# Two-part expert products in 512-column passes, with the halves added by a DMA and Gelu at reload

## The chip, the cores and the metric

One core of one Trainium2 chip runs the whole program as a single launch. The metric is the device time of one execution in microseconds (us); the runs shown give their median.

## The reference

A block of two layers with 256 tokens of width 1024 is followed by a second block (FFN, neighbourhood attention, short convolution) of the same size. The change lies in the expert network at the end of each layer of the first block. All is float32.

```python
q = (xblk @ w_query).reshape(B, TOKEN_BLOCK, N_PEER_HEADS, 2, SUBKEY_DIM)
s = jnp.einsum('bthpd,hpnd->bthpn', q, sub_keys).astype(jnp.float32)
vals, idx = lax.top_k(s, PEER_TOPK)
...
u = expert_u[eidx]
h = jnp.einsum('btd,bthkd->bthk', xblk, u)
act = jax.nn.gelu(h, approximate=False) * g
return jnp.einsum('bthk,bthkd->btd', act, expert_v[eidx])
```

There are 128 x 128 = 16384 experts; each token uses 16 of them for each of 8 heads.

## The kernel before

The program is written out engine by engine: each engine has its own instruction list and the order in it is fixed by hand. Engines wait for one another through named semaphores. PE is the matrix engine, DVE the vector engine, ACT the scalar engine; POOL and SP issue transfers.

**Two-part products.** Every float32 operand is split into a high part, rounded to the matrix engine's format, and a low part, the remainder. A weight unit is 128 x 1024 (512 KB). SP loads it into a ring of four (`raw`). ACT copies it as the high part (`wh`, helper `hi`, L886, or `hi_whole`, L894, for a whole unit at once), DVE subtracts that from the original to get the low part (`wl`, `lo`, L1496, or `lo_whole`, L1537). `wh` and `wl` are rings of four half units. PE then multiplies high by high, high by low and low by high; low by low is left out. PE frees each half unit with the semaphore `halves_free`.

**First expert products** (`expert_u.l`, l = 0, 1; 128 units). The kernel computes the products of all tokens with all experts instead of gathering them. Unit u holds 128 experts; its eight contraction blocks are multiplied with the activations XH (high) and XL (low), 256 columns each. The loop on PE calls `tile` (L2779), which issues three passes of 256 columns per block through `three` (L2771). PSUM banks 4 and 5 alternate. ACT evacuates each unit with Gelu into one of two buffers `HS` (L1270; the last two units go to `routed`), POOL stores that to `h_spill` in DRAM (L791), and ACT waits before a buffer is used again for the store of two units earlier (`h_stored`). PE may begin a unit when the bank's last evacuation is done (`group_free`).

In the same units DVE does other work between its `lo` calls. In units 0 to 59, here called the search, it finds each token's best experts; ACT helps with an Exp after units 22 and 50 (`EXP_AT`). In units 60 to 123, here called the gates, four tokens per unit get their gate matrix: DVE builds one-hot matrices, ACT scales them by the weights (L1255), PE multiplies them (`spread_choices`, L3181), and two units later ACT copies out the low half (L1260, 512 columns) and DVE adds the high half into `gates` in the large buffer `arena`.

**Second expert products** (`expert_v.l`, 128 units). SP reloads h of unit j into one of four buffers `HV` (L697, `load_h`), after DVE has used the buffer's last content. In SP's list the reload stands between the weight loads. DVE multiplies it by the gates (`gated`, L2241), ACT makes the high part of that row (`row_highs`, L1238), DVE the low part (`row_lows`, L2249), and PE adds the unit's products into four banks (L2888 to L2890). Further weights for later layers (folds) are worked off by DVE in some of these units.

An existing helper, so far used in the query stage and others (L2795 to L2798), makes the same product with wider passes. Its third operand `pair[2]` is a view in which the 256 high and the 256 low columns of one contraction block lie side by side:

```python
def merged_passes(out, n, a, b, pair, kt):
    high, both = pair[0][:, kt, :], pair[2][:, kt, :]
    if kt < KT - 1:
        pe.matmul(out, wh[:, n % 4, a:b], both, start=kt == 0, stop=False, skip_group_check=True)
        return pe.matmul(out[:, 0:T], wl[:, n % 4, a:b], high, start=False, stop=False, skip_group_check=True)
    pe.matmul(out[:, 0:T], wl[:, n % 4, a:b], high, start=False, stop=False, skip_group_check=True)
    return pe.matmul(out, wh[:, n % 4, a:b], both, start=False, stop=True, skip_group_check=True)
```

The bank then holds two halves of 256 columns, whose sum is the product.

## Time and profile before

| | |
|---|---|
| median of 3 runs | 3425.05 us (3424.61 to 3427.47) |
| the profiled execution, its own time | 3429.86 us |
| its span in the profile | 3428.1 us |
| busy: PE / DVE / ACT / POOL | 98% / 86% / 61% / 6% of the span |
| DMA | 799 MB, mean 233 GB/s |

The page gives each engine's busy time over the span and in 40 slices, the granted clock, the transfers by queue, the chain of work that ended last, and the costliest groups of instructions. A group's line has the code line, the engine, the operation, what it writes and reads, how often, its busy time, the mean length of one, and the idle time before it with what ended it. Instructions of one engine overlap in the records (a new one begins before the last one's end is recorded), so the distance from start to start is often shorter than the length of one, and a busy engine need not be the one that sets the pace. A timeline has start, duration, engine, line, operation, names.

### The profile page before, as it was taken

The numbers are of one execution on the slowest core, as the hardware profiler recorded it, in microseconds if no ns is written. First come the engines' busy times: TensorE is split into PE (matmuls) and PEld (weight loads), VectorE is DVE, ScalarE is ACT, GpSimd is POOL, SyncE is SP. The second block draws the span as 40 slices with busy tenths as digits, with TensorE's granted clock in tenths as the row PEclk, the third lists the DMA queues.
The fourth block names the chain that finished last, engine by engine and source line by source line (L and its number), as shares of the span: only waits on it lengthen the run. The fifth ranks groups of instructions, "written<-read, shape, count | busy, mean of one in ns | idle before, by whom it ended". The sixth has DMA issues, their size and how long they took to land.

```text
span 3428.1 us, 62993 instructions
## 1 busy us (share of the span) xinstructions
PE 3373.6 (98%) x21598; PEld 3025.5 (88%) x21598; DVE 2962.8 (86%) x6340; ACT 2091.5 (61%) x4401; POOL 211.1 (6%) x373
## 2 busy tenths in 40 slices
PE   9999999999999999999999999999999999999998
PEld 6989999988888988999998788999988788889887
DVE  7886989989988886999998988888887888888877
ACT  5554569975555664559985555545454755656655
POOL 0000111100000000111110000000001000000000
PEclk9999999999999999999999999999999999999999
DMA  8676665678886747665667777786766188686574
GB/s 322 199 238 235 226 217 193 193 260 288 278 295 213 260 170 266 226 228 196 193 226 266 267 272 241 247 267 221 264 233 228 52 270 269 227 267 222 201 238 153
DMA packets 250728, 798.99 MB, mean 233 GB/s; under 512 B 31472, under 2 KB 64240, under 8 KB 250368
## 3 DMA queue, kind: packets, MB, share of 16 engines
q1 hardware_dynamic: 230832, 738.82, 64.4%
q0 software_dynamic: 19664, 57.37, 4.8%
q8 instruction: 109, 1.79, 0.2%
q14 instruction: 123, 1.01, 0.1%
HBM read 759.87 MB, written 36.20 MB: 232 GB/s over the span
## 4 chain that ended last, share of the span: by engine, by line
PE 85%; DVE 9%; DMA 3%; ACT 2%; issue 1%; SPq 0%; DVEq 0%; ACTq 0%
PE bank L2773 12%; PE bank L2775 12%; PE bank L2774 12%; PE bank L2795 9%; PE bank L2888 8%; PE bank L2890 8%; PE bank L2889 8%; PE bank L2796 4%; DVE wl L1496 2%; DMA raw<-stream 2%; PE bank L3181 2%; PE bank L2798 1%; ACT wh L886 1%; DVE raw L1530 1%; PE bank L3164 1%
## 5 line engine op out<-in xcount | busy, mean ns | idle before, releaser
L886 ACT ACTIVATE wh<-raw 128x512 fp32r<-128x512 f32 x1916 | 1165.6, 630 | 786.3 <-PE bank L2890 350.6
L1496 DVE TENSOR_TENSOR wl<-raw,wh 128x512 fp32r<-128x512 f32 x1900 | 1257.9, 689 | 320.4 <-ACT wh L886 310.9
L2773 PE MATMUL bank<-XHL,wh 128*128 128x256 f32 x3104 | 887.9, 286 | 8.3 <-DVE wl L1496 3.9
L2775 PE MATMUL bank<-XHL,wl 128*128 128x256 f32 x3104 | 878.1, 283 | 0.0
L2774 PE MATMUL bank<-XHL,wh 128*128 128x256 f32 x3104 | 877.8, 283 | 0.0
L2773 PEld LDWEIGHTS bank<-XHL,wh 128*128 128x128 f32 x3104 | 593.0, 191 | 21.5 <-DVE wl L1496 5.9
L2774 PEld LDWEIGHTS bank<-XHL,wh 128*128 128x128 f32 x3104 | 593.5, 191 | 0.7
L2775 PEld LDWEIGHTS bank<-XHL,wl 128*128 128x128 f32 x3104 | 593.5, 191 | 0.0
L2888 PE MATMUL bank<-wh,AH 128*128 128x512 f32 x1464 | 574.4, 392 | 3.8 <-DVE wl L1496 0.9
L2889 PE MATMUL bank<-wl,AH 128*128 128x512 f32 x1464 | 570.5, 390 | 0.0
L2890 PE MATMUL bank<-wh,AL 128*128 128x512 f32 x1464 | 570.1, 389 | 0.0
L2795 PE MATMUL bank<-XHL,wh 128*128 128x512 f32 x1372 | 493.9, 399 | 3.5 <-DVE XHL L1676 1.9
L2796 PE MATMUL bank<-XHL,wl 128*128 128x256 f32 x1372 | 384.9, 281 | 0.0
L2888 PEld LDWEIGHTS bank<-wh,AH 128*128 128x128 f32 x1464 | 274.9, 188 | 70.6 <-DVE wl L1496 12.5
L2890 PEld LDWEIGHTS bank<-wh,AL 128*128 128x128 f32 x1464 | 274.8, 188 | 58.5
L2889 PEld LDWEIGHTS bank<-wl,AH 128*128 128x128 f32 x1464 | 275.1, 188 | 54.3
L2795 PEld LDWEIGHTS bank<-XHL,wh 128*128 128x128 f32 x1372 | 258.0, 188 | 63.7 <-issue 4.9
L2796 PEld LDWEIGHTS bank<-XHL,wl 128*128 128x128 f32 x1372 | 259.1, 189 | 7.5
L1270 ACT ACTIVATE side<-bank 128x256 f32<-128x256 f32 x252 | 96.7, 385 | 177.9 <-PE bank L2775 165.7
L791 POOL DMA_DIRECT2D h_spill<-side x252 | 136.9, 543 | 973.2 <-ACT side L1270 962.3
L1255 ACT ACTIVATE by_weight<-side,arena 128x128 fp32r<-128x128 f32 x512 | 162.9, 393 | 0.0
L2241 DVE TENSOR_TENSOR side<-side,arena 128x256 f32<-128x256 f32 x256 | 159.2, 622 | 0.1
(353 smaller groups left out, 4882.9 us busy)
## 6 DMA issues: line engine op xcount, KB each, us to landing
raw<-stream SPq DMA_DIRECT2D x1316, 512.0 KB, 4.4
side<-h_spill SPq DMA_DIRECT2D x256, 128.0 KB, 4.6
h_spill<-side POOLq DMA_DIRECT2D x252, 128.0 KB, 3.6
arena<-stream SPq DMA_DIRECT2D x24, 512.0 KB, 15.1
arena<-norm_rows POOLq DMA_DIRECT2D x40, 128.0 KB, 4.6
arena<-rpb POOLq DMA_DIRECT2D x16, 256.0 KB, 6.0
arena<-gate_spill POOLq DMA_DIRECT2D x10, 256.0 KB, 4.9
X<-x_t SPq DMA_DIRECT2D x2, 512.0 KB, 5.4
```

The source lines that it names most:

```text
L886: act.activation(wh[:, n % 4, :], raw[:, q % 4, HALF * half:HALF * (half + 1)], ACT.Copy).then_inc(hi_ready, 1)
L1255: last = act.activation(by_weight[b % 2][:, n, part, :], unweighted[:, n * P:(n + 1) * P], ACT.Copy, scale=weight_parts[part][:, t:t + 1])
L1496: tt_op(wl[:, n % 4, :], raw[:, q % 4, HALF * half:HALF * (half + 1)], wh[:, n % 4, :].bitcast(F32), SUB).then_inc(lo_ready, 1)
L2241: tt_op(AP_[:, j % 2, :].unsqueeze(2), HV[:, j % 4, :].unsqueeze(2), gates[:, :, bass.ds(j, 1)], MUL).then_inc(gate_done, 1)
L2773: pe.matmul(out, wh[:, n % 4, a:b], moving_h, start=start, stop=False, skip_group_check=check)
L2774: pe.matmul(out, wh[:, n % 4, a:b], moving_l, start=False, stop=False, skip_group_check=check)
L2775: return pe.matmul(out, wl[:, n % 4, a:b], moving_h, start=False, stop=stop, skip_group_check=check)
L2795: pe.matmul(out, wh[:, n % 4, a:b], both, start=kt == 0, stop=False, skip_group_check=True)
L2796: return pe.matmul(out[:, 0:T], wl[:, n % 4, a:b], high, start=False, stop=False, skip_group_check=True)
L2888: pe.matmul(out, high, wh[:, n % 4, :], start=first, stop=False)
L2889: pe.matmul(out, high, wl[:, n % 4, :], start=False, stop=False)
L2890: last = pe.matmul(out, low, wh[:, n % 4, :], start=False, stop=final)
```

## The change

In units 4 to 116 of the first expert products (`JOINED`, 113 of 128 in each layer) PE calls `merged_tile`, which issues `merged_passes` per block, in place of `tile`. ACT evacuates the bank's 512 columns with a plain copy into one of four slots at the end of `arena`, waiting for the addition of the unit that last used the slot. POOL stores the slot's first 256 columns to `h_spill`; when that has landed (`high_stored`), it issues a transfer that adds the second 256 columns to the same place in DRAM, after the next unit's store. Gelu is applied by ACT in the second products, in place on the reloaded buffer, two units ahead of the row's use, and DVE's `gated` waits for it (`h_ready`). ACT takes up the Gelu table again once, after the second Exp. The other units are as before.

```diff
--- before.py
+++ after.py
@@ -412,6 +412,8 @@
     CANDIDATES = 4 * TOPK + 4 * (TOPK - 4)
     DECODE, DECODED = 25088, 25088 + 5 * P
 
+    JOINED = range(4, 117)
+    JOINED_AT, JOINED_SLOTS = 30208, 4
     CTX, BIAS, X2, TAB2, RMS2 = 0, 2048, 10240, 14336, 16128
     QT, KTL, KTC, TMP, VNAT = 16384, 18432, 22528, 26624, 28672
     ZSQ = VNAT
@@ -554,6 +556,8 @@
     lows_copied = sem("lows_copied")
     h_stored = [sem(f"h_stored{i}") for i in range(2)]
     h_loaded = [sem(f"h_loaded{i}") for i in range(4)]
+    high_stored = [sem(f"high_stored{i}") for i in range(2)]
+    h_ready = sem("h_ready")
     gate_done = sem("gate_done")
     ctx_staged = [sem(f"ctx_staged{i}") for i in range(2)]
     row_high = sem("row_high")
@@ -608,6 +612,15 @@
 
         return routed[:, u - LATE_H, :] if u >= LATE_H else HS[:, u % 2, :]
 
+    def joined_view(u, a=0, b=2 * T):
+
+        at = JOINED_AT + 2 * T * (u % JOINED_SLOTS)
+        return arena[:, at + a:at + b]
+
+    def joined_upto(l, u):
+
+        return sum(v % 2 == u % 2 and (v <= u or n < l) for n in range(l + 1) for v in JOINED)
+
     WHOLE_UNITS = range(GATES_FROM + 2, GATES_FROM + BATCHES)
 
 
@@ -786,9 +799,21 @@
                     .then_inc(c_stored, 16)
                 pool.wait_ge(c_stored, 48)
             U = stages[f"expert_u.{l}"]
+            def add_low(u):
+
+                pool.wait_ge(high_stored[u % 2], 16 * joined_upto(l, u))
+                pool.dma_start(h_spill[u, :, :], joined_view(u, T, 2 * T), accum_op=ALU.add).then_inc(h_stored[u % 2], 16)
+
             for u in range(KEYS):
                 pool.wait_ge(group_free, 2 + U.g + u + 1)
-                pool.dma_start(h_spill[u, :, :], h_view(u)).then_inc(h_stored[u % 2], 16)
+                if u in JOINED:
+                    pool.dma_start(h_spill[u, :, :], joined_view(u, 0, T)).then_inc(high_stored[u % 2], 16)
+                    if u - 1 in JOINED:
+                        add_low(u - 1)
+                    if u + 1 not in JOINED:
+                        add_low(u)
+                else:
+                    pool.dma_start(h_spill[u, :, :], h_view(u)).then_inc(h_stored[u % 2], 16)
             pool.wait_ge(onehots_free, 2 + BATCHES * (l + 1))
             for n, after in ((0, 2), (1, 5), (2, 30)) if l else ((2, 1), (0, 4), (1, 7)):
                 pool.wait_ge(halves_free, SLOTS + 2 * (stages[f"expert_v.{l}"].s + after))
@@ -1257,28 +1282,42 @@
                     last.then_inc(weighted_ready, 1)
                 for b in batches_of(u - 2):
                     act.wait_ge(onehots_free, 2 + first + b + 1)
+                    if (b + 1) * HOT > JOINED_AT:
+                        for v in JOINED[-2:]:
+                            act.wait_ge(h_stored[v % 2], 16 * (KEYS // 2 * l + v // 2 + 1))
                     act.activation(A(b * HOT, HOT).rearrange("p (t w) -> p t w", w=P), gate_halves(b)[:, :, 1, :],
                                    ACT.Copy).then_inc(lows_copied, 1)
                 group_done(U, u)
-                if u >= LATE_H:
+                if u in JOINED:
+                    if u - JOINED_SLOTS in JOINED:
+                        act.wait_ge(h_stored[u % 2], 16 * (KEYS // 2 * l + (u - JOINED_SLOTS) // 2 + 1))
+                elif u >= LATE_H:
                     act.wait_ge(unweighted_ready, first + BATCHES)
                     act.wait_ge(onehots_ready, first + BATCHES)
                 elif l or u >= 2:
                     act.wait_ge(h_stored[u % 2], 16 * (KEYS // 2 * l + u // 2))
                 if u - 1 in EXP_AT:
                     hi(U, u + 2)
-                act.activation(h_view(u), banks[4 + (U.g + u) % 2][:, 0:T], ACT.Gelu).then_inc(group_free, 1)
+                if u in JOINED:
+                    act.activation(joined_view(u), banks[4 + (U.g + u) % 2][:, :], ACT.Copy).then_inc(group_free, 1)
+                else:
+                    act.activation(h_view(u), banks[4 + (U.g + u) % 2][:, 0:T], ACT.Gelu).then_inc(group_free, 1)
                 if u in EXP_AT:
                     hi(U, u + 2)
                     act.wait_ge(top_shifted, seen("top_shifted"))
                     w = A(CHOICES + 384 * EXP_AT.index(u) + 256, P)
                     act.activation(w, w, ACT.Exp).then_inc(top_exp, 1)
+                    if u == EXP_AT[-1]:
+                        take_table(ACT.Gelu)
 
             hi(V, 1)
             row_highs(1)
             for j in range(2, KEYS):
                 hi(V, j)
                 row_highs(j)
+                if j + 2 in JOINED:
+                    act.wait_ge(h_loaded[(j + 2) % 4], 16 * (KEYS // 4 * l + (j + 2) // 4 + 1))
+                    act.activation(HV[:, (j + 2) % 4, :], HV[:, (j + 2) % 4, :], ACT.Gelu).then_inc(h_ready, 1)
                 k = ctx_tile_at(j, 1) if l else None
                 if k is not None:
                     if k == 0:
@@ -2237,7 +2276,10 @@
 
             def gated(j):
 
-                dve.wait_ge(h_loaded[j % 4], 16 * (KEYS // 4 * l + j // 4 + 1))
+                if j in JOINED:
+                    dve.wait_ge(h_ready, len(JOINED) * l + j - JOINED.start + 1)
+                else:
+                    dve.wait_ge(h_loaded[j % 4], 16 * (KEYS // 4 * l + j // 4 + 1))
                 tt_op(AP_[:, j % 2, :].unsqueeze(2), HV[:, j % 4, :].unsqueeze(2),
                       gates[:, :, bass.ds(j, 1)], MUL).then_inc(gate_done, 1)
 
@@ -3184,7 +3226,10 @@
 
             for u in range(KEYS):
                 pe.wait_ge(group_free, U.g + u + 1)
-                tile(U, u, 0, 0, banks[4 + (U.g + u) % 2][:, 0:T], first_pair)
+                if u in JOINED:
+                    merged_tile(U, u, 0, 0, banks[4 + (U.g + u) % 2][:, :], first_pair)
+                else:
+                    tile(U, u, 0, 0, banks[4 + (U.g + u) % 2][:, 0:T], first_pair)
                 if u == 0:
                     pe.wait_ge(route_evacuated, 8 * (l + 1))
                 if u == TURN_AT:
```

The engines' lists show where instructions now stand. First ACT in the gates, over two units (`by_weight` are the scaled one-hot matrices, `arena<-bank` from L1260 the low half of the gates, `wh<-raw` the next unit's high part). Before:

```order
L1255 ACTIVATE by_weight_52<-side,arena 128x128 x3
L1255 ACTIVATE by_weight_52<-side,routed 128x128 x2
L1260 ACTIVATE arena<-bank 128x512 [waits onehots_free]
L1270 ACTIVATE side<-bank 128x256 [waits h_stored0,halves_free]
L894 ACTIVATE wh<-raw 128x1024 [waits halves_free,raw_ready1]
L1255 ACTIVATE by_weight_53<-side,arena 128x128 [waits onehots_free,unweighted_ready]
```

With the change:

```order
L1280 ACTIVATE by_weight_52<-side,arena 128x128 x3
L1280 ACTIVATE by_weight_52<-side,routed 128x128 x2
L1288 ACTIVATE arena<-bank 128x512 [waits onehots_free]
L1302 ACTIVATE arena<-bank 128x512 [waits h_stored0,halves_free]
L919 ACTIVATE wh<-raw 128x1024 [waits halves_free,raw_ready1]
L1280 ACTIVATE by_weight_53<-side,arena 128x128 [waits onehots_free,unweighted_ready]
```

The evacuation of L1270 has become that of L1302, at the same place and twice as wide.

Then POOL's list around the end of the joined units in layer 0 (units 115 and 116, then 117 to 127). Before, one store per unit:

```order
L791 DMA h_spill<-side 128x256 [waits group_free,c_stored]
L791 DMA h_spill<-side 128x256 [waits group_free] x125
L791 DMA h_spill<-routed 128x256 [waits group_free] x2
L799 DMA c_kept<-c_spill 128x1024 [waits halves_free,onehots_free]
L799 DMA c_experts<-c_spill 128x1024 [waits halves_free]
```

With the change (L810 is the store, L805 the adding transfer, L816 the store of the other units):

```order
L810 DMA h_spill<-arena 128x256 [waits group_free]
L805 DMA h_spill<-arena 128x256 [waits high_stored0]
L810 DMA h_spill<-arena 128x256 [waits group_free]
L805 DMA h_spill<-arena 128x256 [waits high_stored1]
L805 DMA h_spill<-arena 128x256 [waits high_stored0]
L816 DMA h_spill<-side 128x256 [waits group_free] x9
L816 DMA h_spill<-routed 128x256 [waits group_free] x2
```

Each addition stands one store behind its own; the last one follows directly.

Last ACT in the second products, two units. Before:

```order
L886 ACTIVATE wh<-raw 128x512 [waits halves_free,raw_ready0]
L886 ACTIVATE wh<-raw 128x512 [waits halves_free]
L1238 ACTIVATE AH<-side 128x256 [waits halves_free,gate_done]
L886 ACTIVATE wh<-raw 128x512 [waits halves_free,raw_ready1]
L886 ACTIVATE wh<-raw 128x512 [waits halves_free]
L1238 ACTIVATE AH<-side 128x256 [waits halves_free,gate_done]
```

With the change:

```order
L911 ACTIVATE wh<-raw 128x512 [waits halves_free]
L1263 ACTIVATE AH<-side 128x256 [waits halves_free,gate_done]
L1320 ACTIVATE side<-side 128x256 [waits h_loaded2]
L911 ACTIVATE wh<-raw 128x512 [waits halves_free,raw_ready1]
L911 ACTIVATE wh<-raw 128x512 [waits halves_free]
L1263 ACTIVATE AH<-side 128x256 [waits halves_free,gate_done]
L1320 ACTIVATE side<-side 128x256 [waits h_loaded3]
```

The Gelu (L1320) stands behind the row's high part, ahead of the next weight copy, and waits for a reload.

## Rows read from the trace of the kernel before

**Rows 1.** The page: granted clock, 40 slices, in tenths

```profile
PEclk9999999999999999999999999999999999999999
```

**Rows 2.** Busy by stretch: search, gates (layer 0), second products (layer 1)

```profile
core 0: us, PE busy (x) PEld busy (x) DVE busy (x) ACT busy (x) POOL busy (x), PEclk, DMA share, GB/s
320.00:466.00 146.00, 145.46 (x1208) 145.12 (x1209) 144.57 (x576) 74.69 (x155) 27.16 (x51) 1.00 0.69 229
520.00:700.00 180.00, 180.00 (x1473) 177.40 (x1473) 180.00 (x343) 178.37 (x448) 28.57 (x53) 1.00 0.60 192
1800.00:2040.00 240.00, 238.24 (x1034) 192.30 (x1033) 215.87 (x404) 135.39 (x258) 1.60 (x3) 1.00 0.77 266
```

**Rows 3.** Line L1270, 331 to 473 us: duration, first and last start

```profile
L1270 ACT ACTIVATE side<-bank x49: 380/385/387, 332.4 to 471.1; 128x256 f32<-128x256 f32 x49
```

**Rows 4.** Line L2773, 400 to 420 us: first pass per block

```profile
L2773 PE MATMUL bank<-XHL,wh x56: 283/283/283, 399.9 to 419.7; 128*128 128x256 f32 x56
```

**Rows 5.** DVE's waits, 316 to 540 us: total, times, longest

```profile
DVE wl L1496 <- ACT wh L886: 10.6, 9, 3.1
```

**Rows 6.** Timeline of ACT in the gates: start, duration, instruction

```profile
601.41 0.39 ACT L1270 ACTIVATE side<-bank 128x256 f32<-128x256 f32 x1
601.69 1.05 ACT L894 ACTIVATE wh<-raw 128x1024 fp32r<-128x1024 f32 x1
...
604.40 0.58 ACT L1260 ACTIVATE arena<-bank 128x512 f32<-128x512 f32 x1
604.92 0.39 ACT L1270 ACTIVATE side<-bank 128x256 f32<-128x256 f32 x1
...
607.62 0.58 ACT L1260 ACTIVATE arena<-bank 128x512 f32<-128x512 f32 x1
608.27 0.39 ACT L1270 ACTIVATE side<-bank 128x256 f32<-128x256 f32 x1
```

**Rows 7.** ACT groups, 1800 to 2040 us: busy, mean ns, idle before

```profile
L886 ACT ACTIVATE wh<-raw 128x512 fp32r<-128x512 f32 x172 | 108.9, 635 | 104.8 <-PE bank L2890 81.5 <-DMA raw<-stream 22.8
L1238 ACT ACTIVATE AH<-side 128x256 fp32r<-128x256 f32 x86 | 34.7, 403 | 0.0
```

**Rows 8.** Timeline of PE in the query stage of layer 0

```profile
249.66 0.40 PE L2795 MATMUL bank<-XHL,wh 128*128 128x512 f32 x1
249.90 0.28 PE L2796 MATMUL bank<-XHL,wl 128*128 128x256 f32 x1
250.02 0.40 PE L2795 MATMUL bank<-XHL,wh 128*128 128x512 f32 x1
...
252.47 0.40 PE L2795 MATMUL bank<-XHL,wh 128*128 128x512 f32 x1
```

**Rows 9.** Line L1270 over the whole span: its table loads

```profile
L1270 ACT ACT_TABLE_LOAD  x4: 1283/1283/1283, 388.4 to 1526.8; - x4
```

**Rows 10.** Line L791, POOL's stores, 330 to 470 us

```profile
L791 POOL DMA_DIRECT2D h_spill<-side x48: 542/542/545, 330.2 to 466.0; - x48
...
DMA to landing us min/median/max: 2.4/3.8/5.2
```

**Rows 11.** Line L697, SP's reloads, 1800 to 2040 us

```profile
DMA to landing us min/median/max: 3.1/4.9/7.2
```

**Rows 12.** Timeline of SP in the second products of layer 1

```profile
1854.79 0.42 SPq L697 DMA_DIRECT2D side<-h_spill  x1
```

**Rows 13.** Line L697, 1854.7 to 1855.3 us: that reload's landing

```profile
DMA to landing us min/median/max: 6.1/6.1/6.1
```

**Rows 14.** Timeline of ACT in the second products of layer 1

```profile
1859.05 0.40 ACT L1238 ACTIVATE AH<-side 128x256 fp32r<-128x256 f32 x1
1859.92 0.63 ACT L886 ACTIVATE wh<-raw 128x512 fp32r<-128x512 f32 x1 [0.48 <-PE bank L2890]
```

**Rows 15.** DVE groups from 1800 to 2040 us

```profile
L1496 DVE TENSOR_TENSOR wl<-raw,wh 128x512 fp32r<-128x512 f32 x172 | 114.7, 690 | 24.1 <-ACT wh L886 23.4
```

## The prediction

> **What bounds the kernel now.** The change touches two stages of each of the two layers: the first expert products (128 units, L3185 to L3187) and the second ones, where their results are reloaded. I read the clock first: it is at its upper level, 2.4 GHz, in every slice [rows 1], so nothing below is a matter of clock. Then the busy time by stretch [rows 2], because one average hides three regimes.
>
> *Search* (units 0 to 59 of the first products; 320 to 466 us): PE is busy 145.46 of 146.00 us, DVE 144.57, ACT half of it. 49 evacuations start between 332.4 and 471.1 us [rows 3], a unit every 2.89 us. PE's first pass of a block starts 56 times from 399.9 to 419.7 us [rows 4]: 0.36 a block, 0.12 a pass, and eight blocks make 2.88. PE sets the pace. DVE, which searches and makes the low halves between, has only 1.43 us free (146.00 less 144.57). It gets air at the end: 10.6 us of waiting for ACT's high halves in all [rows 5].
>
> *Gates* (units 60 to 123; 520 to 700 us): DVE is busy 180.00 of 180 us, ACT 178.37, PE 180.00 [rows 2]. All three are full. One turn of two units on ACT lasts from the Gelu at 601.41 to that at 608.27, or 3.43 us a unit [rows 6].
>
> *Second products* (1800 to 2040 us): PE is busy 238.24 of 240, ACT 135.39, with 104.8 us idle before its weight copies [rows 2, 7].
>
> **The change part by part.** Durations come from the profiled execution of 3429.86 us (span 3428.1 and 1.8 around it); it lies 4.81 above the median of 3425.05, so the sum is taken from 3429.86 and 4.81 comes off.
>
> *Passes.* 113 of 128 units per layer (4 to 116) issue one 512-column and one 256-column pass per contraction block instead of three of 256. The columns stay 768. The query stage already works so: its wide pass starts at 249.66, the narrow one at 249.90, the next wide one at 250.02, and eight blocks after the first one stands 252.47 [rows 8]. That is 2.81 us a unit against 2.88, a gain of 0.07. For 53 units (4 to 56) this is 3.7 us a layer, if DVE follows. DVE's work is unchanged and its free 1.43 us [rows 2] covers only the part up to 466 us; the units behind, where it waits, add some 0.3. Between 1.7 and 3.7 I take 2.5, nearer the first, since DVE's row is the fuller one. **Two layers: -5.0 us** (bounds -3.4 and -7.4).
> The Trainium skill (TensorE: Matmul & The Clock Gate, Back-to-back issue gap) gives a gap of N/2.4 + 2.5 ns, so the wider pass saves only one 2.5 ns floor per block. By it the term would be an estimated -2.1 us at most (2.5 ns x 8 x 53 x 2). The rows start a 256-column pass every 120 ns [rows 4] where it says 109, so I keep the rows.
>
> *Evacuation.* In these units ACT copies 512 columns where it applied Gelu to 256. Before the gates it has room (74.69 busy of 146.00). In the gates it has almost none. The nearest row is the 512-column copy from the same memory that ACT already makes there, 0.58 us against 0.39 for the Gelu [rows 6]. Start to start the copy holds ACT 0.52 (604.40 to 604.92) and the Gelu 0.28 (601.41 to 601.69), so 0.24 more. ACT's only slack in a turn is the 0.65 at 607.62, 0.13 above the copy's 0.52, or 0.065 a unit. A unit grows by 0.24 - 0.065 = 0.175 us, to 3.605. About 55 units per layer have the full load (62 to 116): 9.6 us. The lower bound uses the durations, 0.19 - 0.065 = 0.125, or 6.9; the upper one lets no slack help, 0.24, or 13.2. PE's gain is worth nothing there, since DVE, full at 3.43, would not let a unit be shorter. **Two layers: +19.2 us** (13.8 to 26.4).
> The Exp in units 22 and 50 no longer throws Gelu's table out each time: two table loads of 1283 ns fewer per layer [rows 9], on ACT in the search, where it is half idle. Nothing; were that cover gone, 2.6 us a layer.
>
> *Spill by two transfers.* POOL stores the first half, waits until the previous unit's store has landed, and issues an adding transfer. A store takes 3.8 us to land and 0.54 of POOL [rows 10]; two issues fit in a unit, and the DMA engines, 0.60 to 0.69 busy [rows 2], get 128 KB more beside the unit's 640. No row shows an adding transfer. It must read what it adds to before it writes: the bounds are the store's 3.8 and a reload plus a store, 4.9 [rows 11] + 3.8 = 8.7. I take 4.8, nearer the store, because it is still one issue and one landing of the same 128 KB. Who waits? ACT, before copying unit u, needs the addition of u-4 landed. In the search that addition is issued once the store has landed, 0.58 + 3.8 = 4.4 after the copy began, and lands at 9.2; the slot is wanted at 4 x 2.81 = 11.2. Nothing waits up to a landing of 6.8. Behind the addition on POOL's queue stands the next store, wanted 2 x 2.81 + 0.58 = 6.2 after the same copy: not late.
> At unit 117 the wait is for unit 115, two units back: the addition is issued 3.60 + 0.58 + 0.54 = 4.7 after that copy and lands at 9.5, while ACT arrives at 7.2. It stands 2.3 us, with the next weight copy behind it on its queue and DVE and PE behind that. Unit 118 waits no longer than that delay. **Two layers: +4.6 us** (0 to 12, the upper end with 8.7).
>
> *Gelu at reload.* 113 Gelus of about 0.40 us (the row copy has the same shape [rows 7]) go to ACT in the second products, between the row copy and the next weight copy. There ACT stands idle 104.8 us over 86 units, 1.2 each: it fits. But the Gelu waits for the reload. SP issued one at 1854.79 and it landed 6.1 us later, at 1860.9 [rows 12, 13], 1.4 after ACT finished the row copy of 1859.05 (+0.40) that now comes before its Gelu, and ACT took its next weight copy at 1859.92 [rows 14]. That copy would move to about 1861.2, 1.3 late. The ring of four half units gives 1.4 x 3 = 4.1 us from the freed slot to the need, less 0.64 for the high copy [rows 7] and 0.69 for the low one [rows 15]: 2.7 in hand. So most of it is hidden, except where DVE is behind as well, in the folds. I take 1 us in layer 0 and 3 in layer 1, **+4.0 us** (0 to 8). DVE itself needs the value a row copy later and does not wait.
>
> Sum: -5.0 + 19.2 + 4.6 + 4.0 = +22.8. 3429.86 + 22.8 - 4.81 = **3448 us**. With the ends that go together, -7.4 + 13.8 to -3.4 + 26.4 + 12 + 8, it is 3431 to 3468.
>
> **The rivals.** *Slow addition*: the adding transfer takes 8.7 us. Then it lands 4.4 + 8.7 = 13.1 after the copy, and four slots allow a unit every 3.28 us in the search, 0.40 more than 2.88. Over 49 units (8 to 56) that is +19.6 instead of -2.5, and the wait at 117 grows by 3.9: 26 us a layer, 3500 us. For it: no row has such a transfer, and reloads reach 7.2 [rows 11]. Against: the limit of 6.8 leaves 3 us above a store. The Trainium skill (Collectives: The Full Stack, The bandwidth ceiling: the fold count and why AG ≠ RS ≠ AR) says an add on the way needs two source reads and runs at half a copy's rate. On the store's time this would be an estimated 7.6 us, above the 6.8; no run so far shows it.
>
> *Late reloads reach PE*: half of layer 1's 84 middle units lose half of the 1.3 us, 27 us instead of 4: 3471. Against it stands the 2.7 us in hand; for it, DVE's 215.87 busy of 240 [rows 2].
>
> *Faster*: PE alone sets the gates' pace, and DVE and ACT only look full because their rows overlap. Then the larger copy is hidden, units 60 to 116 also gain 0.07 (57 x 2 x 0.07 = 8.0), the search gains 7.4, and the additions land in time: 3429.86 - 15.4 - 4.81 = 3410. It decides at the unit's time in the gates: below 3.43 it is right. For it: PE's 180.00 of 180. Against: ACT's turn has 0.13 us of slack in 6.86.
>
> *Nothing to measure*: only the lower bound of the copy is paid (+13.8), the search gains all (-7.4), and the other two terms vanish: 3431, at the edge of the 0.2% (6.9 us) that a measurement of this kernel can tell from no change.
>
> **How the numbers follow.** The forecast has 0.68, slow addition 0.08, late reloads 0.09, faster 0.07, nothing to measure 0.08. The likeliest case gives 3448. The range 3428 to 3476 holds the forecast's own ends, nothing to measure and late reloads (3471), about 0.83; the two cases left out are 3410 and 3500. Faster by over 0.2% (under 3418): 0.07. Within 0.2%: 0.11, the case named and the forecast's lower tail. Slower: 0.82.
>
> **What would show it.** Right: a unit of the search near 2.83 us; a unit of the gates near 3.6 with ACT at 180 of 180 and DVE now waiting; ACT idle some 2 us at unit 117 for the spill; second products still near 2.8 us a unit (86 row copies in 240 us [rows 7]). Wrong: gates at 3.43 or less (ACT was not the bound); a search above 2.9 with ACT waiting for the spill (slow addition); PE waiting for low halves in the second products (late reloads).

## The result and the profile after

| | before | changed |
|---|---|---|
| median of 4 runs each | 3426.26 us (3424.61 to 3428.34) | 3482.06 us (3476.45 to 3484.47) |
| ratio, 95% interval | | 1.0157, 1.0145 to 1.0169 |
| the profiled execution, its span | 3429.86, 3428.1 | 3483.92, 3482.1 |

Slower, as forecast, but by 55.8 us where 23 were forecast, and above the range's end of 3476. The stages below are taken from the starts of the evacuations (units of the first products) and, for the second products, from the evacuation of unit 127 to the end of the last row copy; in us, layer 0 / layer 1.

| stage | before | changed | difference | forecast, both layers |
|---|---|---|---|---|
| search, units 4 to 59 | 163.3 / 163.1 | 170.4 / 173.2 | +7.1 / +10.0 | -5.0 |
| gates, units 60 to 115 | 191.5 / 191.5 | 196.3 / 196.3 | +4.8 / +4.8 | +19.2 |
| units 116 to 118 | 10.2 / 10.2 | 14.0 / 15.6 | +3.8 / +5.4 | +4.6 |
| second products | 348.3 / 350.2 | 360.3 / 358.7 | +11.9 / +8.5 | +4.0 |

Units 0 to 3 and 119 to 126 differ by 0.2 at most. Four terms were forecast, and all four were missed, by 5 to 22 us and in both directions.

The granted clock of the changed kernel stands at its upper level in every slice of its page: the row is the same as in [rows 1].

Busy time by stretch of the changed kernel (search and gates of layer 0, second products of layer 1), to be read against [rows 2]:

```profile
330.00:466.00 136.00, 131.60 (x734) 111.92 (x732) 130.18 (x524) 75.89 (x139) 62.89 (x89) 1.00 0.98 260
520.00:700.00 180.00, 174.95 (x1027) 152.25 (x1027) 177.55 (x333) 180.00 (x436) 73.46 (x102) 1.00 0.91 225
1828.00:2187.00 359.00, 354.14 (x1520) 281.71 (x1520) 309.02 (x583) 234.69 (x503) 7.17 (x13) 1.00 0.77 260
```

In the search, PE and DVE now stand for 4.4 and 5.8 us of 136, with ACT far from full, and the DMA engines went from 0.69 to 0.98. In the gates ACT is the engine at 180.00 of 180, and PE and DVE have air. In the second products PE stands 4.9 us of 359.

Who waits, search of the changed kernel, 330 to 490 us, first ACT and then POOL (engine, line waited for, total us, times, longest):

```profile
ACT arena L1302 <- DMA h_spill<-arena: 45.9, 29, 4.2
ACT arena L1302 <- PE bank L2840: 23.4, 19, 2.0
```

```profile
POOL h_spill L805 <- DMA h_spill<-arena: 71.8, 47, 4.5
POOL h_spill L810 <- ACT arena L1302: 9.1, 6, 2.5
```

L1302 is the 512-column copy, L810 the store of the first half, L805 the adding transfer. ACT's copies wait for the spill, which the forecast said would not happen up to a landing of 6.8 us. The line view of L805, 330 to 466 us, answers to [rows 10]:

```profile
L805 POOL DMA_DIRECT2D h_spill<-arena x43: 858/863/1207, 336.6 to 463.8; - x43
...
DMA to landing us min/median/max: 3.3/5.3/6.8
```

The addition lands in 5.3 us, within 0.5 of the 4.8 assumed. So its landing is not what failed. The store beside it (line view of L810, same window) needs more than the 3.8 us of [rows 10]:

```profile
DMA to landing us min/median/max: 3.1/5.0/6.9
```

POOL's timeline shows what failed (start, duration, instruction, idle time before and its releaser):

```profile
400.43 0.86 POOL L810 DMA_DIRECT2D h_spill<-arena  x1
402.86 0.87 POOL L805 DMA_DIRECT2D h_spill<-arena  x1 [1.57 <-DMA h_spill<-arena]
403.42 0.87 POOL L810 DMA_DIRECT2D h_spill<-arena  x1
405.65 0.86 POOL L805 DMA_DIRECT2D h_spill<-arena  x1 [1.36 <-DMA h_spill<-arena]
406.21 0.86 POOL L810 DMA_DIRECT2D h_spill<-arena  x1
```

POOL does not wait for a copy at this place. It stands at each addition until the store issued before it has landed, and the next unit's store is behind that wait. The store of 400.43 is followed by its own addition at 405.65, and by the store two units on at 406.21: 5.22 + 0.56 = 5.78 us for two units, 2.89 a unit, which is more than the 2.81 that PE needs. Over the whole window (330 to 466 us) the median is 2.92. A list that runs slower than its source falls behind by any amount, and four slots fill up. The copies then wait for the additions, as ACT's timeline of the same place shows:

```profile
402.32 0.60 ACT L1302 ACTIVATE arena<-bank 128x512 f32<-128x512 f32 x1 [1.34 <-DMA h_spill<-arena]
405.11 0.60 ACT L1302 ACTIVATE arena<-bank 128x512 f32<-128x512 f32 x1 [1.15 <-DMA h_spill<-arena]
```

ACT's timeline in the gates, two units, against [rows 6] (in this stretch the durations run into the next instruction, so the starts are read):

```profile
632.63 1.31 ACT L919 ACTIVATE wh<-raw 128x1024 fp32r<-128x1024 f32 x1
...
635.34 0.83 ACT L1288 ACTIVATE arena<-bank 128x512 f32<-128x512 f32 x1
635.82 0.84 ACT L1302 ACTIVATE arena<-bank 128x512 f32<-128x512 f32 x1
636.29 1.31 ACT L919 ACTIVATE wh<-raw 128x1024 fp32r<-128x1024 f32 x1
...
638.71 0.84 ACT L1288 ACTIVATE arena<-bank 128x512 f32<-128x512 f32 x1
639.19 0.85 ACT L1302 ACTIVATE arena<-bank 128x512 f32<-128x512 f32 x1
639.67 1.32 ACT L919 ACTIVATE wh<-raw 128x1024 fp32r<-128x1024 f32 x1
```

No gap is left in the turn, which takes 7.04 us for two units (632.63 to 639.67) where it took 6.86. The joined copy holds ACT 0.47 to 0.48, not 0.52, and the low half's copy (L1288) went from 0.52 to 0.48 as well.

At unit 117, ACT of the changed kernel:

```profile
701.94 0.97 ACT L1288 ACTIVATE arena<-bank 128x512 f32<-128x512 f32 x1
705.60 0.38 ACT L1304 ACTIVATE side<-bank 128x256 f32<-128x256 f32 x1 [2.69 <-DMA h_spill<-arena]
```

It stands 2.69 us for the spill, where 2.3 was forecast.

In the second products of layer 1, 1828 to 2187 us, ACT's waits and one place of its timeline, against [rows 7, 14] (L911 is the weight copy, L1263 the row copy, L1320 the Gelu on the reload):

```profile
ACT wh L911 <- PE bank L2932: 71.5, 147, 0.7
ACT side L1320 <- DMA side<-h_spill: 51.1, 47, 2.0
```

```profile
1953.45 0.42 ACT L1263 ACTIVATE AH<-side 128x256 fp32r<-128x256 f32 x1
1955.85 0.42 ACT L1320 ACTIVATE side<-side 128x256 f32<-128x256 f32 x1 [1.97 <-DMA side<-h_spill]
1956.17 1.14 ACT L911 ACTIVATE wh<-raw 128x512 fp32r<-128x512 f32 x2
1957.21 0.40 ACT L1263 ACTIVATE AH<-side 128x256 fp32r<-128x256 f32 x1
```

Behind a reload that has not landed, two weight copies come back to back. The copy before them started at 1952.86, so the first of the two, a half unit (1.4 us) after it by the usual pace, is late by 1.9 us. DVE's low halves follow the copies and PE follows DVE. The waits of PE's weight loads and passes in layer 0 (739 to 1099 us), and those of the weight loads before the change (724 to 1072 us):

```profile
PEld bank L2930 <- DVE wl L1535: 18.1, 22, 1.5
PE bank L2930 <- DVE AL L2291: 8.2, 16, 1.1
```

```profile
PEld bank L2888 <- DVE wl L1496: 4.9, 9, 0.6
```

### The profile page after: what moved, and what is told of

It is laid out like the page before. It is cut to its first block, busy times and chain, and to the rows that moved or that the text cites. A ratio compares the mean times of both kernels' runs of the same rounds, so it can differ in the third digit from the quotient of the medians.

```text
span 3482.1 us, 59829 instructions
## 1 busy us (share of the span) xinstructions
PE 3385.1 (97%) x19790; PEld 2931.3 (84%) x19790; DVE 2967.6 (85%) x6340; ACT 2188.1 (63%) x4625; POOL 411.4 (12%) x599
## 3 DMA queue, kind: packets, MB, share of 16 engines
q0 software_dynamic: 52208, 87.01, 11.5%
## 4 chain that ended last, share of the span: by engine, by line
PE 61%; DVE 12%; DMA 11%; ACT 10%; issue 6%; POOL 1%; SPq 0%; DVEq 0%; ACTq 0%
PE bank L2837 11%; DMA h_spill<-arena 6%; PE bank L2930 6%; PE bank L2932 6%; PE bank L2931 6%; PE bank L2815 6%; PE bank L2817 6%; PE bank L2816 6%; PE bank L2838 5%; ACT by_weight L1280 5%; DVE wl L1535 4%; DMA side<-h_spill 3%; PE bank L2840 2%; ACT wh L919 1%; ACT wh L911 1%
## 5 line engine op out<-in xcount | busy, mean ns | idle before, releaser
L911 ACT ACTIVATE wh<-raw 128x512 fp32r<-128x512 f32 x1916 | 1157.5, 628 | 647.0 <-PE bank L2932 243.5
L2837 PE MATMUL bank<-XHL,wh 128*128 128x512 f32 x2954 | 1069.2, 401 | 31.7 <-DVE wl L1535 15.7
L2838 PE MATMUL bank<-XHL,wl 128*128 128x256 f32 x2954 | 828.2, 280 | 0.0
L2837 PEld LDWEIGHTS bank<-XHL,wh 128*128 128x128 f32 x2954 | 555.1, 188 | 172.6 <-issue 52.5
L2838 PEld LDWEIGHTS bank<-XHL,wl 128*128 128x128 f32 x2954 | 558.2, 189 | 10.3
L2815 PE MATMUL bank<-XHL,wh 128*128 128x256 f32 x1296 | 373.2, 288 | 13.2 <-DVE wl L1576 5.8
L2816 PE MATMUL bank<-XHL,wh 128*128 128x256 f32 x1296 | 367.7, 284 | 0.0
L2817 PE MATMUL bank<-XHL,wl 128*128 128x256 f32 x1296 | 367.7, 284 | 0.0
L2815 PEld LDWEIGHTS bank<-XHL,wh 128*128 128x128 f32 x1296 | 249.4, 192 | 19.4 <-issue 10.8
L1302 ACT ACTIVATE arena<-bank 128x512 f32<-128x512 f32 x226 | 154.3, 683 | 153.9 <-DMA h_spill<-arena 96.8
L2816 PEld LDWEIGHTS bank<-XHL,wh 128*128 128x128 f32 x1296 | 249.7, 193 | 0.8
L2817 PEld LDWEIGHTS bank<-XHL,wl 128*128 128x128 f32 x1296 | 249.4, 192 | 0.0
L805 POOL DMA_DIRECT2D h_spill<-arena x226 | 197.8, 875 | 229.4 <-DMA h_spill<-arena 217.0
L1280 ACT ACTIVATE by_weight<-side,arena 128x128 fp32r<-128x128 f32 x512 | 184.2, 561 | 0.0
L810 POOL DMA_DIRECT2D h_spill<-arena x226 | 155.6, 688 | 200.4 <-ACT arena L1302 189.5
## 6 DMA issues: line engine op xcount, KB each, us to landing
arena<-stream SPq DMA_DIRECT2D x24, 512.0 KB, 15.1
```

The lines of the kernel that those rows point to most:

```text
L805: pool.dma_start(h_spill[u, :, :], joined_view(u, T, 2 * T), accum_op=ALU.add).then_inc(h_stored[u % 2], 16)
L911: act.activation(wh[:, n % 4, :], raw[:, q % 4, HALF * half:HALF * (half + 1)], ACT.Copy).then_inc(hi_ready, 1)
L1280: last = act.activation(by_weight[b % 2][:, n, part, :], unweighted[:, n * P:(n + 1) * P], ACT.Copy, scale=weight_parts[part][:, t:t + 1])
L2815: pe.matmul(out, wh[:, n % 4, a:b], moving_h, start=start, stop=False, skip_group_check=check)
L2816: pe.matmul(out, wh[:, n % 4, a:b], moving_l, start=False, stop=False, skip_group_check=check)
L2817: return pe.matmul(out, wl[:, n % 4, a:b], moving_h, start=False, stop=stop, skip_group_check=check)
```

## The experiments

All differences by stage are against the profile of the kernel before, layer 0 / layer 1. Where one time is given, it is that of one execution, and the kernel before took 3434.91 us on the same chip (first four) or 3429.15 (next four).

### The two halves of the change alone

`search_only`:

```diff
-    JOINED = range(4, 117)
+    JOINED = range(4, 60)
```

> Joined units 4 to 59 only. Theory A (the spill sets the search: in POOL's list each addition waits for a store's landing and the next store stands behind it): the search loses the same 7 to 10 us per layer as with the whole change, the gates take 3.43 us a unit again, a wait of 2 to 3 us moves to units 60 and 61, and the second products lose about half of 12 and 8.5 us. 3450 to 3460 us. Rival (the search only suffers from what the gates delay): the search at 2.83 us a unit, about 3435 us.

`gates_only`:

```diff
-    JOINED = range(4, 117)
+    JOINED = range(60, 117)
```

> Joined units 60 to 116 only. Theory: gates 3.51 us a unit (4.8 us per layer, ACT full), the wait at unit 117 as before 3.8 to 5.4 us, second products lose about half, search as before the change at 2.89. 3450 to 3457 us. Rival (the gates' growth comes from transfers still queued from the search): gates at 3.43, about 3440 us.

`search_only` took 3473.81 us, more than the 3450 to 3460 expected. Units 4 to 59 cost +12.5 / +16.2, and the second products +9.5 / +3.3. ACT's wait for the spill (330 to 490 us) is about that of the full change (45.9):

```profile
ACT arena L1302 <- DMA h_spill<-arena: 50.8, 34, 4.0
```

`gates_only` took 3452.76 us, as expected. The search is where it was (-0.2 / +1.1), the gates cost +4.8 / +4.8, units 116 to 118 +4.8 / +4.6 and the second products +4.1 / +5.2. So the parts of the loss belong to their own stages. The search's part is even larger alone, since what is late at unit 59 is waited for at unit 60 (5.08 us in layer 0), where the plain form begins and asks for the spill two units back.

### The Gelu at reload, and the addition, taken away

`no_reload_gelu` (leaves out the Gelu of the 113 joined units):

```diff
-                if j + 2 in JOINED:
-                    act.wait_ge(h_loaded[(j + 2) % 4], ...)
-                    act.activation(HV[:, (j + 2) % 4, :], HV[:, (j + 2) % 4, :], ACT.Gelu).then_inc(h_ready, 1)
...
-                if j in JOINED:
-                    dve.wait_ge(h_ready, len(JOINED) * l + j - JOINED.start + 1)
-                else:
-                    dve.wait_ge(h_loaded[j % 4], ...)
+                dve.wait_ge(h_loaded[j % 4], ...)
```

> The Gelu of the joined units and the wait for it are left out, the rest of the change stays. Theory (ACT blocked by late reloads costs the 20.4 us of the second products): they return to 348 and 350 us, 3462 us in all. Rival (the second products suffer from transfers or from spilled values that land late): they stay at 359 to 360, 3480 us.

`plain_second` (the second transfer overwrites, so the first half's share of the product is lost):

```diff
-    ... joined_view(u, T, 2 * T), accum_op=ALU.add)...
+    ... joined_view(u, T, 2 * T))...
```

> The second transfer overwrites instead of adding (the sum is left out); waits and order stay. Theory C (the addition itself is slow and fills the DMA engines, 0.98 busy in the search): DMA busy falls to about 0.75, stores land in about 4 us, the search returns to 2.82 to 2.9 us a unit, about 3464 us. Theory A (order and waits of POOL's list alone): DMA and the search stay as with the change, about 3482 us.

`no_reload_gelu` took 3456.78 us, and its second products are back at the old length: -0.2 / +0.1. Everything lost there hangs on that Gelu or on its wait.

`plain_second` took 3459.01 us. The search falls from +7.1 / +10.0 to -1.7 / -1.1, with two transfers a unit as before, the same bytes and the same wait of POOL for the store. ACT hardly waits for the spill any more. Its waits, 330 to 490 us, and the line view of the second transfer, 330 to 466 us:

```profile
ACT arena L1302 <- PE bank L2840: 61.4, 50, 1.9
ACT arena L1302 <- DMA h_spill<-arena: 4.0, 2, 2.3
```

```profile
L805 POOL DMA_DIRECT2D h_spill<-arena x46: 540/540/917, 336.2 to 465.7; - x46
...
DMA to landing us min/median/max: 3.0/4.4/5.7
```

With plain transfers beside it the store, too, lands in 4.4 us instead of 5.0. The second transfer starts 0.3 us behind that landing, as in the changed kernel, so POOL's loop is (4.4 + 0.3 + 0.54) / 2 = 2.6 us a unit: shorter than a unit. That the addition is behind the loss is shown. The DMA engines are at 0.88 here (330 to 466 us), not at the 0.75 expected. This run can't say whether it acts by way of POOL's list or by filling the DMA engines.

### POOL's list, the slots or the DMA engines

`search_8_slots`:

```diff
-    JOINED = range(4, 117)
-    JOINED_AT, JOINED_SLOTS = 30208, 4
+    JOINED = range(4, 60)
+    JOINED_AT, JOINED_SLOTS = 28160, 8
```

> Only units 4 to 59 take the new form, with eight slots of 512 columns in the free part of arena instead of four; compared with search_only, whose units 4 to 59 took 12.4 us longer than before in layer 0 and 16.2 in layer 1, with ACT standing 50.8 us for the spill between 330 and 490 us. Theory 'too few slots': the additions come in time on average and only their spread makes ACT wait, so eight slots remove the wait and the search falls to about -1 to +1 us a layer. Theory 'POOL's list': store, wait for its landing, addition, next store is a loop of (5.3 + 0.56) / 2 = 2.93 us a unit that no number of slots changes; the stretch stays 10 us or more longer, since eight slots only delay the moment ACT begins to wait by 4 x (2.93 - 2.82) = 0.4 us. Theory 'full DMA engines' (0.98 busy): the same as POOL's list; the next run tells those two apart.

`search_add_behind` has this as well, and on POOL (with four semaphores where there were two for each kind of transfer):

```diff
                     pool.dma_start(h_spill[u, :, :], joined_view(u, 0, T))...
-                    if u - 1 in JOINED:
-                        add_low(u - 1)
+                    if u - 2 in JOINED:
+                        add_low(u - 2)
                     if u + 1 not in JOINED:
+                        add_low(u - 1)
                         add_low(u)
```

> As search_8_slots, and POOL adds the second half of the unit two before instead of the last one, so that its wait for the store has nearly always ended when it comes to it and the next store is not held back. Theory 'POOL's list': POOL is then busy 2 x 0.86 = 1.7 us of a unit's 2.82 and waits for nothing but ACT; units 4 to 59 take -2 to +2 us against before in each layer, and ACT does not wait for the spill. Theory 'full DMA engines': the transfers themselves take 0.98 of a 2.95 us unit; they pile up instead, weights from SP land later or the additions do, and the stretch stays 8 us or more longer than before a layer.

`search_8_slots` took 3473.82 us: units 4 to 59 +14.3 / +15.1. The units run at 2.81 to 2.88 us on average up to 48, and then the eight slots are full too; unit 60 alone lasts 16.05 us, against 3.08 before, until the late additions are in. More room only put the payment off.

`search_add_behind` took 3452.42 us. Units 4 to 58 now run as fast as in `plain_second` or faster (2.811 us for units 4 to 7, 2.87 for units 8 to 19 and 24 to 47, 2.82 for 50 to 56). What is left of units 4 to 59 (+4.1 / +4.4) is one stand at unit 60: 9.82 and 9.95 us where it was 3.08, for the three additions that close the stretch. It puts the stretch outside the -2 to +2 expected; the units ahead of it gain 2.7 / 2.5. The windows of this kernel and POOL's waits (330 to 490 us):

```profile
330.00:466.00 136.00, 135.09 (x763) 116.71 (x762) 133.91 (x523) 81.31 (x149) 66.52 (x92) 1.00 1.00 272
```

```profile
POOL h_spill L810 <- ACT arena L1304: 79.3, 53, 2.8
POOL h_spill L805 <- DMA h_spill<-arena: 0.5, 1, 0.5
```

The DMA engines are even fuller, 1.00, and PE is busy 135.09 of 136. So the full engines by themselves held up no engine in the search; the order of POOL's list did. In this order a store is issued ahead of an addition and not right behind one, and its landing (line view of L810, 330 to 466 us) is shorter than in the changed kernel:

```profile
DMA to landing us min/median/max: 3.0/4.5/5.5
```


### One unit later for the Gelu, no wait at unit 117, and half the copy

`gelu_next_no_tail`:

```diff
-                elif l or u >= 2:
+                elif (l or u >= 2) and u - 2 not in JOINED:
...
-                if j + 2 in JOINED:
-                    act.wait_ge(h_loaded[(j + 2) % 4], ...)
-                    act.activation(HV[:, (j + 2) % 4, :], ...)
+                if j + 1 in JOINED:
+                    act.wait_ge(h_loaded[(j + 1) % 4], ...)
+                    act.activation(HV[:, (j + 1) % 4, :], ...)
```

> The full change with two edits in stretches apart from one another. In the second products ACT applies Gelu to the reload of unit j + 1 behind the row copy of unit j, instead of j + 2. Theory 'late reload' (ACT waits for a transfer that has not landed and holds back the next weight copy): the reload has a unit of 2.8 us more to land, ACT's waits for h_loaded nearly vanish, and the second products go from +11.9 and +8.5 us back to 0 to +3 a layer. Theory 'ACT's extra work' (0.4 us a unit with its place in the order, not the landing): the second products stay +6 or more, or grow, since DVE now needs the Gelu of j + 1 at once (gated) and waits for ACT. At units 117 and 118 ACT no longer waits for the spill of two units earlier (its buffer was read long before): the tail (units 116 to 118) returns to 10.2 us, +0 instead of +3.8 and +5.4, and the time is not given back in units 119 to 126. Together about 3482 - 9 - 14 to -20 = 3453 to 3459 on the chip of the record.

`half_copy`:

```diff
-    ... joined_view(u, T, 2 * T), accum_op=ALU.add)...
+    ... joined_view(u, 0, T))...
...
-    act.activation(joined_view(u), banks[4 + (U.g + u) % 2][:, :], ACT.Copy)...
+    act.activation(joined_view(u, 0, T), banks[4 + (U.g + u) % 2][:, 0:T], ACT.Copy)...
```

> The full change, but ACT copies only the 256 columns of the first half out of the bank, and the second transfer stores them once more (the low part of the product and the addition are left out). The engines' work is then as in plain_second but for 256 columns of each copy. Theory 'ACT's larger copy' for the gates: units 60 to 115 take 191.5 us as before or, if PE or DVE can use it, up to 4 less (57 x 0.07), against 196.3 with the full copy. Rival 'transfers' (two POOL transfers a unit slow the other loads in the gates): 195 or more stays. Search: as plain_second, -1 to -2.5 a layer; second products +7 to +13 as in plain_second, for the reload is the same there.

`gelu_next_no_tail` took 3450.93 us. The second products are at +0.2 / +0.0 with every Gelu still in place, and units 116 to 118 at +0.1 / +0.8. ACT's groups, 1800 to 2040 us (busy, mean ns, idle before): the Gelu waits for nothing.

```profile
L911 ACT ACTIVATE wh<-raw 128x512 fp32r<-128x512 f32 x174 | 110.1, 634 | 76.4 <-PE bank L2932 62.5 <-DMA raw<-stream 13.6
L1263 ACT ACTIVATE AH<-side 128x256 fp32r<-128x256 f32 x86 | 34.7, 403 | 0.0
L1320 ACT ACTIVATE side<-side 128x256 f32<-128x256 f32 x83 | 33.6, 405 | 0.0
```

So it was the wait that cost 20 us and not the work. The gates are at +5.3 / +5.5 here. The search of this run has the change's own code and came out at +8.7 / +3.9, against +7.1 / +10.0 in the change: this stage, where waits chase each other, varies by several us from run to run. The mechanism stands on the differences of 10 us and more, not on these.

`half_copy` took 3443.44 us. The gates are at -0.1 / -0.1, with two transfers a unit as in `plain_second`, whose gates cost +4.8: the 256 columns more per copy on ACT are the whole cost of the gates. The second products stay at +12.5 / +7.6, as expected, for the Gelu waits there as before. The search comes to -3.2 / -2.9, somewhat more than the 1 to 2.5 expected. No transfer stands in the way of the passes here. DVE probably still does: units 8 to 47 take 2.85 us on average, where units 4 to 7 take 2.81, and DVE is busy 43.84 of 44 us (376 to 420). And not all of the gain is the passes' own. In the kernel before PE stands after the second Exp, which ACT's table loads and a late store delay:

```profile
471.28 0.39 PE L2773 MATMUL bank<-XHL,wh 128*128 128x256 f32 x1 [0.28 <-ACT side L1270]
475.55 0.39 ACT L1270 ACTIVATE side<-bank 128x256 f32<-128x256 f32 x1 [3.01 <-DMA h_spill<-side]
```

Around this place PE's first passes start 0.80, 0.46 and 0.55 us apart, once each, in place of 0.36: some 0.7 us in layer 0, and 0.4 by the same reading in layer 1. In `half_copy` and `search_spread` PE does not stand there. That leaves some 2.5 us a layer for the passes. Whether the spared table loads or the additional buffers took the stand away was not tested.

### The parts mended

`search_mended` is `search_add_behind` with the two edits of `gelu_next_no_tail`; `all_mended` has the same for units 4 to 116, with six slots (`JOINED_AT, JOINED_SLOTS = 29184, 6`).

> The new form in units 4 to 59 alone, with eight slots, additions two units behind their stores, Gelu on the reload of unit j + 1, and no wait for the spill where a plain unit follows a joined one. Theory (each cost of the change was a wait of its own, the passes are a true gain): units 4 to 59 as in search_add_behind without its stand at unit 60 (9.82 us against 3.08): -0.4 + 4.6 - 6.8 = -2.6 us a layer; units 60 to 115 +0 (the second stand, 5.5 against 3.8 at unit 61, goes too); second products 0 to +1. In all -4 to -6 us against before on the same chip, about 0.15%, on the border of what can be told. Rival 'the wait only moves': with the stand at unit 60 gone, the late additions hold up the gates or the reloads and 4 us or more a layer come back there; then +3 to +10 us.

> The full change (units 4 to 116) with the same four edits, but six slots so that the gates' buffer reaches them later. Theory: search -2.6 us a layer, gates +4.8 to +5.4 (the larger copy on ACT, which nothing here touches), tail 0 to +1, second products 0 to +1: +2 to +5 a layer, in all +5 to +9 us against before on the same chip. If the search stays +5 or more a layer, six slots or the full DMA engines hold it up after all; if the gates fall to their old time, the copy was not what lengthened them.

`search_mended`: 3427.37 us against 3428.54, ratio 0.9997 (0.9988 to 1.0006). Units 4 to 59 gain 2.3 / 2.2, second products -0.2 / +0.2, but units 60 to 115 lose 2.3 / 1.5. The 4 to 6 us expected did not come. The rival was right in part: the wait moved, to unit 62. POOL's timeline there:

```profile
491.86 1.76 POOL L805 DMA_DIRECT2D h_spill<-arena  x2 [1.15 <-issue]
495.01 0.86 POOL L805 DMA_DIRECT2D h_spill<-arena  x1 [1.39 <-DMA h_spill<-arena]
495.55 1.45 POOL L817 DMA_DIRECT2D h_spill<-side  x2
```

The three closing additions stand ahead of the store of unit 60 (L817), whose buffer ACT wants at unit 62:

```profile
ACT side L1306 <- DMA h_spill<-side: 2.9, 1, 2.9
```

`all_mended`: 3434.68 us, ratio 1.0018 (1.0009 to 1.0028). Units 4 to 59 -2.4 / -2.2, gates +4.9 / +4.9, units 116 to 118 +0.2 / +0.6, second products -0.3 / -0.0: as expected, with the DMA engines at 1.01 and 0.91 in search and gates.

`search_spread` is `search_mended` with the last two additions behind the stores of units 60 and 61:

```diff
-                    if u - 2 in JOINED:
-                        add_low(u - 2)
-                    if u + 1 not in JOINED:
-                        add_low(u - 1)
-                        add_low(u)
                 else:
                     pool.dma_start(h_spill[u, :, :], h_view(u))...
+                if u - 2 in JOINED:
+                    add_low(u - 2)
```

> As search_mended, but the last two additions follow the stores of units 60 and 61 instead of standing together ahead of unit 60's store. Theory: the stand of 2.9 us at unit 62 in search_mended (units 61 to 62 took 6.47 and 5.68 us against 3.77) came from unit 60's store waiting behind those additions on POOL's queue; it goes, units 60 to 115 return to +0 to +0.5, and each layer gains what units 4 to 59 gain, 2.3 us: -4 to -5 us against before, a ratio of 0.9985 to 0.9990. Rival: the wait moves on once more (the gates' first stores or the reloads are late) and the ratio stays at 0.9997.

3423.13 us against 3429.25, ratio 0.9982 (0.9973 to 0.9992): 0.18% faster than the kernel before, a little more than expected. Units 4 to 59 gain 2.5 / 2.2, units 60 to 118 +0.0, second products -0.1 / -0.1. Its search:

```profile
330.00:466.00 136.00, 135.02 (x763) 116.65 (x762) 133.91 (x524) 80.94 (x148) 66.58 (x92) 1.00 1.00 271
```

Of the 6.1 us by the medians, 4.9 are in these stages by the profile; the rest lies elsewhere in the program and is not explained (this run's profile also reaches unit 0 2.1 us earlier, where the two programs are the same).

## Why the prediction was right or wrong

**Passes: right in size, with a part that was not forecast.** "For 53 units ... I take 2.5" a layer. The first units of the changed kernel (4 to 7) run at 2.811 us, the 2.81 read from the query stage [rows 8], and `half_copy` gains 3.2 / 2.9, `plain_second` 1.7 / 1.1 with the full copy beside it. Some 0.7 / 0.4 of these gains is PE's stand after the second Exp, which went; the prediction put the spared table loads, one of its two possible causes, at nothing. The formula that the prediction takes from the Trainium skill (TensorE: Matmul & The Clock Gate, Back-to-back issue gap) is given there for an isolated matmul, and the same section says that it over- or under-counts in a stream of weight loads and matmuls, which this is. It would have made an estimated 2.1 us for both layers; `half_copy` measured 6.1, or some 5.0 without the stand, so the rows were the better guide.

**Spill by two transfers: the step that failed first.** "Nothing waits up to a landing of 6.8" followed one unit from its copy to its slot's next use, with the store landing in 3.8 us, and the addition landed at 5.3. But it took the addition's issue as coming when the store has landed, and the next store's as free: "Behind the addition on POOL's queue stands the next store ... not late." Each wait of POOL starts from an issue that the wait before delayed. Store, landing, addition, store of two units on is a loop. With 5.2 to 5.3 us from a store to its addition (a landing of 5.0 and 0.3 more) and 0.56 from there to the next store it needs 2.9 us a unit, where 2.81 are allowed; with the store's old 3.8 [rows 10] it would have needed (3.8 + 0.3 + 0.56) / 2 = 2.3. So the store's landing, taken over from the kernel with one transfer a unit, was mis-sized, and the loop was not seen. With a plain second transfer a unit the store lands in 4.4; with additions it lands in 5.0 right behind one, and in 4.5 ahead of one (`search_add_behind`), though the engines are fuller there. This points to the place behind an addition; no run tests that alone. Hence a search of +17.1 for both layers instead of -5.0. `search_add_behind` shows that POOL's order is the cause: with eight slots but the old order the search loses 14.3 / 15.1, with the new order it gains until unit 59. The rival of a slow addition named the right place, ACT's wait for the spill, and the wrong cause, a landing of 8.7. By the Trainium skill, as the prediction cites it (Collectives: The Full Stack, The bandwidth ceiling: the fold count and why AG ≠ RS ≠ AR), half the rate meant an estimated landing of 7.6; 5.3 was measured.

**Evacuation in the gates: right mechanism, mis-sized.** "A unit grows by 0.24 - 0.065 = 0.175 us, to 3.605": measured 3.513, +0.086, 9.6 instead of 19.2 us for both layers and below the lower bound of 13.8. ACT is full, as forecast, DVE has 2.45 us of 180 free where it had none, and `half_copy` gives all of it back. The 0.52 that the copy was to hold ACT was read at one low half's copy, and it held slack. In the kernel before (531 to 700 us) the Gelu starts 0.50 to 0.65 us after that copy, 0.583 on average over 49 units; in the changed kernel, where ACT is full, the next copy starts 0.476 to 0.480 after it. So the copy's own cost is 0.476 - 0.281 = 0.195, and the slack was 0.583 - 0.478 = 0.105 a unit and not 0.065: 0.195 - 0.105 = 0.09.

**Unit 117: right mechanism, mis-sized.** ACT stands 2.69 us in layer 0, near the 2.3 forecast, but 4.5 in layer 1, and units 116 to 118 cost 9.2 for both layers, not 4.6. Why layer 1 waits longer stays open. Without the wait it is gone (+0.1 / +0.8).

**Gelu at reload: the second step that failed.** "2.7 in hand. So most of it is hidden" set 1.3 us of lateness against the ring's reserve (1.4 x 3 is 4.2, so by its own rows 2.9). The lateness was sized well: ACT waits 48 times in layer 0 and 47 in layer 1, in all 92.6 us (41.5 + 51.1), or 1.0 each, up to 3.3 and 2.0. What failed is the reserve: PE's weight loads wait 18.1 us for low halves in layer 0, against 4.9 before. A reserve that one late copy leaves whole is used up by a row of them; that is an argument, which no run tests by itself. The stage lost 20.4 us instead of 4. This is the rival of late reloads with its sign, PE waiting for low halves; but it put 27 us on layer 1 alone, and the loss was 11.9 in layer 0 and 8.5 in layer 1. That the wait and not ACT's work is the cause is shown by `gelu_next_no_tail`: the same 113 Gelus a layer, one unit later, cost 0.2.

**Faster, and nothing to measure:** neither. The gates stayed ACT's, so the unit did not fall under 3.43. But the passes' gain was real, and most of what `search_spread` keeps.

The sum by measured terms is +17.1 + 9.6 + 9.2 + 20.4 = 56.3; units 0 to 3 and 119 to 126 give back 0.5, and the rest of the program about 1.7: the 54.06 by which the profiled executions differ.

## What to carry to other kernels

When two dependent transfers are issued from one in-order queue, work out the time of the loop (issue, landing, next issue) against the pace of the producer, not only the landing against the slot's next use; issuing the dependent one a unit later takes more buffers (eight or six slots here instead of four) and frees the queue. When an engine whose list is in order gets an operation that waits for a transfer, move it as late as its consumer allows before counting its duration; here ACT had been busy for 135 of 240 us [rows 2], and its wait cost 20 us all the same. Before reading how long an instruction holds a busy engine, look for a place where that engine is full, since elsewhere the distance from start to start holds slack. And close a stretch of late transfers in the same rhythm as it ran, since whatever is flushed at its end stands ahead of the next stage's first store.

## What the runs showed of the hardware

An adding transfer of 128 KB from SBUF to DRAM is dear on the DMA engines and cheap in latency. The row of POOL's queue in the page of `plain_second` and of the changed kernel (packets, MB, share of 16 engines):

```profile
q0 software_dynamic: 30512, 87.01, 7.1%
```

```profile
q0 software_dynamic: 52208, 87.01, 11.5%
```

In the kernel before it is 19664 packets and 4.8%. A plain store thus makes (30512 - 19664) / 226 = 48 packets, and an addition (52208 - 30512) / 226 = 96 more. In engine time (share x span x 16 engines: 2633, 3927 and 6407 us) a store takes 5.7 us and an addition 5.7 + 11.0 = 16.7, nearly three times as much for the same bytes. Its median landing is 5.3 us against 4.4 for the plain transfer, and its issue holds POOL for some 0.86 us in the line view, against 0.54; the queue's neighbours start 0.56 after it all the same.

DMA engines at 1.00 busy over the whole search (`search_spread`) left PE busy 135.02 of 136 us. The stores land later there, in 4.6 us against 3.8 before, but a full share alone does not say that an engine waits for them.

A copy of 512 columns from PSUM holds ACT 0.473 to 0.480 us from start to start where ACT is full, whether another such copy follows or a weight copy (51 of each in the gates of the changed kernel, 520 to 700 us). Ahead of a Gelu of 256 columns it can be as short: 0.479, 0.477 and 0.479 in the first three pairs behind unit 116 of `plain_second` (698 to 706 us). The 0.50 to 0.65 of the kernel before is therefore not the copy's own time.
